# Router logits of one MoE layer: summed in four column quarters of TensorE, with the mean sums and ScalarE's root moved to later places in the tile's order

## The chip, the cores and the metric

The kernel runs on one core of one Trainium2 chip. The time is the device time of one execution in microseconds (us), and lower is better. Engines have names in the profile: PE is TensorE's matmuls, PEld its weight loads, DVE is VectorE, ACT is ScalarE, POOL is GpSimd and SP is the engine that issues most transfers. Each engine executes its own instructions in order, and they wait for one another through semaphores.

## The reference, cut to what matters

One encoder layer with 16 + 2048 tokens of 1024 numbers. Two head groups (window attention, and a convolution with LayerNorm and swish) are mixed by one output projection; after that comes a mixture of 32 experts of which each token takes 4.

```python
conv = silu(layer_norm(depthwise_conv(a * sigmoid(g))))
h = h + concat([attn, conv]) @ w_out
hn = rms_norm(h, norm2_g)
logits = hn @ router_w + router_b            # float32, 1024 -> 32
top_val, top_idx = top_k(logits, 4)
gates = softmax(top_val)
# ragged expert matmuls on the tokens sorted by expert, weighted by gates, added to h
```

The change lies wholly in the second and fourth line of this: the LayerNorm of the convolution group (its mean and variance over channels) and the router's logits.

## The kernel before, in words

The program has five stages one after the other: `project`, `attend`, `route`, `plan`, `experts`. The change is in `route`, which does everything between attention and the experts for 16 tiles of 128 tokens. On each engine it is a software pipeline written by hand: a list of pairs (lag, task), and at iteration i of the list each task is done for tile i - lag. `unrolled` (TensorE, GpSimd) and `pipeline` (the others, with a hardware loop in the middle) expand it. So the list of an engine is the order of its queue, and there are 25 iterations, i from 0 to 24.

On TensorE, iteration i holds: `project_left` (lag 6, the left 512 columns of the output projection, 24 matmuls in three parts high x high, high x low, low x high), `ranks` (lag 8, three small products for the tokens' places and the turned gates), `turn` (lag 7, eight transposes of the normed rows into `tp_ps`), `biases` (lag 8, gates x expert biases), `variance` (lag 2) and `mean` (lag 0, sums over the convolution's 512 channels by a matrix of ones), `project_right` (lag 6), and `router` (lag 7, eight float32 matmuls of `hnT` with the router's weights into 32 columns of `lg_ps`).

On ScalarE, iteration i holds `copy_gates` (9, L1185), `root_conv` (3, L1201, the square root of the variance), `copy_turned` (8, L1175, `tp_ps` to `hnT`), `split_high` (6, L1160), `square` (7, L1166 and the root L1169), `exponentials` (8, L1179), `square_conv` (1, L1191), `sigmoid_conv` (4, L1210) and, in the first six iterations, the rounding of the projection's weights. A function whose table isn't the active one has an ACT_TABLE_LOAD ahead of it; Copy and Square stand in any table, Sqrt, Exp and Sigmoid in one each.

On VectorE: `put_rows` and `add_biases` (9), `split_low` (6), `residual` (7, L1333), `centre` (1, L1418, subtracts the mean), `pick_top` (8, the four best logits), `norm_rows` (7), `weigh_top` (8, the gates, ending in L1378 `gate_parts`), `scale_conv` (3), `swish` (5).

The waits that tie these together for one tile: `residual` waits for the end of `project_right`; `square` on ScalarE for `residual`; `norm_rows` for the root; `exponentials` for `pick_top`, which waits for the router's logits; `weigh_top` for the exponentials; `ranks` for `weigh_top`; `copy_gates` for `ranks`; and `biases` for `copy_gates`. On the side of the convolution `square_conv` waits for `centre`, `root_conv` for `variance` and for a `mean` (both use bank `mv_ps`, L1198), `centre` for `mean`.

Of the kernel before, what the change touches and what calls it, by code (L numbers as in the profile page):

```python
# [23 lines left out]
ALU = mybir.AluOpType  # L24
ACT = mybir.ActivationFunctionType
# [3 lines left out]
P = 128  # L29
D = 1024  # L30
KD = D // P
# [901 lines left out]
def route(k):  # L933
# [4 lines left out]
    with ExitStack() as ctx:  # L938
        def sb(name, shape, dt=F32):
            return ctx.enter_context(nc.sbuf_tensor("route_" + name, shape, dt))  # L940

        def two(name, shape, dt=F32):
            return [sb(f"{name}{s}", shape, dt) for s in range(2)]
# [32 lines left out]
        hnT = sb("hnT", [P, KD, P])  # L976
        logits = sb("logits", [P, EXPERTS])
        best = two("best", [P, 8])
        best_i = sb("best_i", [P, 8], U32)
# [22 lines left out]

        w_loaded = [sem(f"w_loaded{kk}") for kk in range(KD)]
        w_high_ready = sem("w_high_ready")
# [29 lines left out]
        hn_turned = sem("hn_turned")  # L1034
        hnT_ready = sem("hnT_ready")
        router_ready = sem("router_ready")
        logits_taken = sem("logits_taken")
# [12 lines left out]
        vec_setup = sem("vec_setup")  # L1050
        root_ready = sem("root_ready")
        chain0, chain1, chain2 = sem("vec_chain_norm"), sem("vec_chain_pick"), sem("vec_chain_place")
# [4 lines left out]
        W_STEPS = [[], [0], [1, 2], [3, 4], [5, 6], [7]]  # L1057

        b_low = slice(2 * EXPERTS, 3 * EXPERTS)
        b_raw = x_t[0]  # L1060
        w_raw = h2 + hn + h2b + [hnT[:, :, :].rearrange("p k t -> p (k t)"), x_t[1]]

# [13 lines left out]
        with nc.Block() as block:  # L1076
# [69 lines left out]
            def _(act):  # L1146
# [25 lines left out]
                def copy_turned(t, par, m):  # L1172
                    act.wait_ge(hn_turned, t + 1)
                    wait(act, router_ready, t)
                    nc.scalar.activation(hnT[:, :, :], tp_ps[:, :, :], ACT.Copy).then_inc(hnT_ready, 1)  # L1175

                def exponentials(t, par, m):
                    act.wait_ge(best_ready, t + 1)
                    nc.scalar.activation(powers[par][:, :], best[par][:, 0:TOP], ACT.Exp, bias=neg_best[:, 0:1],  # L1179
                                         accum_out=power_sum[par][:, :]).then_inc(powers_ready, 1)  # L1180
# [33 lines left out]
                def weight_high(t, par, m):  # L1214
                    for kk in weights_at(t):
                        if kk % 2 == 0:
                            act.wait_ge(w_loaded[kk], 32 if kk < GROUP else 16)
                            nc.scalar.activation(w_high[:, kk, :], w_raw[kk][:, :], ACT.Copy).then_inc(w_high_ready, 1)

                pipeline(act, TILES, [(9, copy_gates), (3, root_conv), (8, copy_turned), (6, split_high), (7, square),  # L1220
                                      (8, exponentials), (1, square_conv), (4, sigmoid_conv), (0, weight_high)])

            @block.tensor
            def _(pe):
# [23 lines left out]
                def turn(t, par, m):  # L1248
                    pe.wait_ge(hn_ready, t + 1)

                    wait(pe, hnT_ready, t)
                    for kk in range(KD):
# [45 lines left out]
                def variance(t, par, m):  # L1298
# [4 lines left out]
                    for c in range(CC):  # L1303
# [3 lines left out]

                unrolled(pe, TILES, [(6, project_left), (8, ranks), (7, turn), (8, biases), (2, variance), (0, mean),
                                     (6, project_right), (7, router)])

            @block.vector
            def _(dve):
# [4 lines left out]
                nc.vector.tensor_copy(col[:, :], col_i[:, :])  # L1317
                nc.vector.tensor_copy(token[:, :], token_i[:, :])
                setup.after(nc.vector.memset(k.count[:, :], 0.0))

# [110 lines left out]
                def weight_parts(t, par, m):  # L1431
                    for kk in weights_at(t):
                        if kk % 2 == 1:
                            dve.wait_ge(w_loaded[kk], 32 if kk < GROUP else 16)
                            nc.vector.tensor_copy(w_high[:, kk, :], w_raw[kk][:, :]).then_inc(w_high_odd, 1)
# [4 lines left out]
                    if isinstance(t, int) and t == len(W_STEPS) - 1:  # L1440
# [599 lines left out]
```

## Time and profile before

| | us |
|---|---|
| median of three runs (3570.52 to 3572.58) | 3570.72 |
| the profiled execution, its own time | 3573.76 |
| its span, first to last instruction of the program | 3572.2 |
| of it: `route`, first matmul at 714.2 to last at 1028.1 | 313.9 |
| of it: the experts, after 1075 | about 2497 |

The profile is of one execution; its own time is 3.0 us above the median of the runs. Times of rows below count from the start of its span. A row of the timeline has the start, the length until its last instruction ends, and how many instructions of one kind it joins; a float32 matmul counts twice there, since it goes through the array in two passes. The end of a matmul's row lies some 0.2 us behind the moment at which TensorE goes on to the next, so the time that a group takes on TensorE is read from one row's start to the next row's start.

### The profile page before, as it was taken

What the parts mean: (1) busy time and instruction counts of PE and PEld (TensorE: products, weight loads), DVE (VectorE), ACT (ScalarE), POOL (GpSimd) and SP (SyncE); (2) the same over time, 40 slices, a digit from 0 to 9 for tenths busy, and PEclk for the clock granted to TensorE, in tenths of its full rate; (3) what the DMA queues carried; (4) which work ended last, traced back from release to release, by engine and by line L of the source; (5) the groups of instructions that cost most, each with busy time, mean ns of one, the idle gap of its engine ahead of it and who ended that gap; (6) DMA issues with size and microseconds to landing.
All of it is one profiled execution on the core that took longest, in us unless ns stands there. A gap on an engine that the chain in (4) does not pass through costs nothing.

```text
span 3572.2 us, 61467 instructions
## 1 busy us (share of the span) xinstructions
PE 3444.2 (96%) x22018; PEld 3063.9 (86%) x22018; DVE 2285.4 (64%) x3068; ACT 1628.6 (46%) x2336; POOL 859.0 (24%) x817
## 2 busy tenths in 40 slices
PE   8999989979949999999999999999999999999998
PEld 6777766668838999999999999899999999999997
DVE  2389988657755555555556666566666676676775
ACT  2222269856623333343444444444444454454454
POOL 0000034324422222222222232212222322322222
PEclk9999989989969999999999999999999999999999
DMA  3000000032224555555556666566667667667666
GB/s 114 24 18 24 1 25 0 1 101 101 96 87 152 165 165 160 166 169 170 172 180 184 187 192 194 176 212 211 212 199 236 215 214 237 215 214 233 216 217 192
DMA packets 385384, 539.82 MB, mean 151 GB/s; under 512 B 22386, under 2 KB 288627, under 8 KB 385236
## 3 DMA queue, kind: packets, MB, share of 16 engines
q1 hardware_dynamic: 356516, 454.56, 38.6%
q0 software_dynamic: 25712, 82.50, 10.0%
q10 hardware_dynamic: 3040, 1.14, 0.2%
q8 instruction: 82, 1.34, 0.2%
q14 instruction: 34, 0.28, 0.0%
HBM read 478.74 MB, written 59.38 MB: 151 GB/s over the span
## 4 chain that ended last, share of the span: by engine, by line
PE 69%; DMA 0%; issue 0%; DVE 0%; ACT 0%; POOLq 0%; POOL 0%; ACTq 0%
PE experts_gu_ps L1887 15%; PE experts_gu_ps L1886 15%; PE experts_gu_ps L1888 15%; PE experts_dn_ps L1902 8%; PE experts_dn_ps L1900 8%; PE experts_dn_ps L1901 8%; PE experts_xt_ps L1865 2%; DMA experts_xs<-hn_rows,experts_index 0%; DMA experts_index<-slot_list 0%; DVE experts_wl L1934 0%; ACT experts_wh L1801 0%; POOL experts_xs L1738 0%; POOLq L1594 0%; POOLq L1602 0%; DVE experts_xl L1942 0%
## 5 line engine op out<-in xcount | busy, mean ns | idle before, releaser
L1886 PE MATMUL experts_gu_ps<-experts_xh,experts_wh 128*128 128x256 f32 (+12 forms) x4096 | 1185.7, 289 | 4.6 <-issue 3.0
L1887 PE MATMUL experts_gu_ps<-experts_xl,experts_wh 128*128 128x256 f32 (+12 forms) x4096 | 1186.3, 290 | 0.0
L1888 PE MATMUL experts_gu_ps<-experts_xh,experts_wl 128*128 128x256 f32 (+12 forms) x4096 | 1185.5, 289 | 0.0
L1934 DVE TENSOR_TENSOR experts_wl<-experts_raw,experts_wh 128x2048 fp32r<-128x2048 f32 x388 | 1012.1, 2616 | 193.4 <-ACT experts_wh L1801 193.4
L1886 PEld LDWEIGHTS experts_gu_ps<-experts_xh,experts_wh 128*128 128x128 f32 x4096 | 779.9, 190 | 6.6 <-issue 5.4
L1887 PEld LDWEIGHTS experts_gu_ps<-experts_xl,experts_wh 128*128 128x128 f32 x4096 | 780.2, 190 | 1.2
L1888 PEld LDWEIGHTS experts_gu_ps<-experts_xh,experts_wl 128*128 128x128 f32 x4096 | 779.8, 190 | 0.0
L1801 ACT ACTIVATE experts_wh<-experts_raw 128x2048 fp32r<-128x2048 f32 x388 | 740.3, 1908 | 9.7 <-DMA experts_raw<-in_w_gate_up 9.5
L1968 DVE TENSOR_SCALAR experts_g_act<-experts_gu_ps,bias_gu 128x256 f32<-128x256 f32 (+1 forms) x256 | 137.9, 539 | 633.0 <-PE experts_gu_ps L1888 633.0
L1830 ACT ACTIVATE experts_sg<-experts_g_act 128x256 f32<-128x256 f32 (+1 forms) x256 | 118.3, 462 | 860.0 <-DVE experts_g_act L1968 860.0
L1900 PE MATMUL experts_dn_ps<-experts_wh,experts_ah 128*128 128x512 f32 x1232 | 491.4, 399 | 0.0
L1902 PE MATMUL experts_dn_ps<-experts_wh,experts_al 128*128 128x512 f32 x1232 | 481.8, 391 | 0.0
L1901 PE MATMUL experts_dn_ps<-experts_wl,experts_ah 128*128 128x512 f32 x1232 | 480.2, 390 | 0.0
L1751 POOL TENSOR_TENSOR experts_sg<-experts_g_act,experts_sg 128x256 f32<-128x256 f32 (+1 forms) x256 | 245.6, 959 | 905.9 <-ACT experts_sg L1830 779.6
L198 DVE SCALAR_TENSOR_TENSOR conv<-hc,taps,conv (+2 forms) x480 | 334.4, 762 | 6.0 <-issue 1.6
L1776 POOL DMA_INDIRECT out<-experts_y_rows,experts_kept x77 | 122.2, 1586 | 818.0 <-ACT experts_y_rows L1847 799.2
L1847 ACT ACTIVATE experts_y_rows<-experts_dn_ps,experts_kept 128x512 f32<-128x512 f32 x154 | 106.0, 689 | 388.1 <-PE experts_dn_ps L1902 388.1
L1902 PEld LDWEIGHTS experts_dn_ps<-experts_wh,experts_al 128*128 128x128 f32 x1232 | 231.2, 188 | 50.0
L1901 PEld LDWEIGHTS experts_dn_ps<-experts_wl,experts_ah 128*128 128x128 f32 x1232 | 231.8, 188 | 45.5
L1900 PEld LDWEIGHTS experts_dn_ps<-experts_wh,experts_ah 128*128 128x128 f32 x1232 | 231.6, 188 | 44.3
L448 PE MATMUL project_u_ps<-project_xT,project_w_in 128*128 128x256 f32 (+1 forms) x1152 | 252.0, 375 | 0.0
L448 PEld LDWEIGHTS project_u_ps<-project_xT,project_w_in 128*128 128x128 f32 x1152 | 217.1, 202 | 31.6 <-issue 6.7
(248 smaller groups left out, 3820.4 us busy)
## 6 DMA issues: line engine op xcount, KB each, us to landing
experts_raw<-in_w_gate_up SPq DMA_DIRECT2D x520, 512.0 KB, 4.4
experts_raw<-in_w_down SPq DMA_DIRECT2D x256, 512.0 KB, 4.7
project_x_rows<-in_x SPq DMA_DIRECT2D x16, 512.0 KB, 3.6
route_x_t<-in_x SPq DMA_DIRECT2D x16, 512.0 KB, 4.1
hn_rows<-route_hn SPq DMA_DIRECT2D x16, 512.0 KB, 2.9
out<-route_h2b SPq DMA_DIRECT2D x16, 512.0 KB, 2.6
project_w_in<-in_w_in SPq DMA_DIRECT2D x8, 896.0 KB, 8.8
hn_rows<-attend_zeros SPq DMA_DIRECT2D x3, 512.0 KB
```

Source lines behind the costliest of these rows:

```text
L198: return k.nc.vector.scalar_tensor_tensor(out=k.conv[:, c, ds(first, width)], in0=k.hc[:, c, ds(first + (1 + t), width)], scalar=k.taps[:, ...
L448: return nc.tensor.matmul(u_ps[:, c, half, 0:cols], w_in[:, kk, first:first + P], xT[par][:, kk, 0:cols], start=kk == 0, stop=kk == KD - 1)
L1751: pool.tensor_tensor(sg[f % 2][:, 0:width], g_act[f % 2][:, 0:width], sg[f % 2][:, 0:width], ALU.mult).then_inc(gs_ready, 1)
L1801: nc.scalar.activation(wh[c % 3][:, part * 4:part * 4 + 4, :], raw[of][:, :, :], ACT.Copy) \
L1886: nc.tensor.matmul(o, h[:, kk, at], xh[:, kk, 0:width], start=kk == 0, stop=False)
L1887: nc.tensor.matmul(o, h[:, kk, at], xl[:, kk, 0:width], start=False, stop=False)
L1888: mm = nc.tensor.matmul(o, lo[:, kk, at], xh[:, kk, 0:width], start=False, stop=kk == KD - 1)
L1900: nc.tensor.matmul(o, ah[:, f, at], h[:, f, :], start=f == 0, stop=False)
L1901: nc.tensor.matmul(o, ah[:, f, at], lo[:, f, :], start=False, stop=False)
L1902: mm = nc.tensor.matmul(o, al[:, f, at], h[:, f, :], start=False, stop=f == F - 1)
L1934: nc.vector.tensor_tensor(wl[c % 3][:, ks, :], raw[(2 * c + part) % 3][:, :, :], wh[c % 3][:, ks, :].bitcast(F32), ALU.subtract) \
L1968: nc.vector.tensor_scalar(g_act[f % 2][:, 0:width], gu_ps[:, f % 2, 0, 0:width], bias_gu[:, f, ds(e, 1)], LIMIT, ALU.add, ALU.min) \
```

## The change

1. The router. The eight matmuls with `hnT` as the loaded operand are replaced by eight with the router's weights as the loaded operand (128 rows, 32 columns), each placed in one of four 32-column quarters of the array; quarter j sums the products of parts j and j + 4 of the 1024 rows. The four partial sums, 4 x 32 logits by 128 tokens, go to `tp_ps[:, 0, :]`. ScalarE copies them into the first part of `hnT` (`copy_quarters`), and one matmul with a 128 x 32 matrix `fold` of ones and zeros adds the four and turns them into `lg_ps` (`router`). `fold` is made once on VectorE.
2. TensorE's order. `mean` stands between the quarters and their sum instead of ahead of `project_right`.
3. VectorE's order. `centre` stands behind `weigh_top` instead of behind `residual`.
4. ScalarE's order. `copy_quarters` stands behind `split_high`; `root_conv` stands behind `exponentials` instead of behind `copy_gates`.
5. The loads of `w_out` share one semaphore per step of `W_STEPS`, so that parts 1 and 2, 3 and 4, 5 and 6 wait for each other's transfers.

```diff
+        W_STEPS = [[], [0], [1, 2], [3, 4], [5, 6], [7]]
+        w_loaded = {}
+        for step in W_STEPS[1:]:
+            w_loaded.update(dict.fromkeys(step, sem(f"w_loaded{step[0]}")))
...
+        quarters = hnT[:, 0, :]
...
+                def copy_quarters(t, par, m):
+                    act.wait_ge(quarters_ready, t + 1)
+                    nc.scalar.activation(quarters, tp_ps[:, 0, :], ACT.Copy).then_inc(quarters_copied, 1)
...
-                pipeline(act, TILES, [(9, copy_gates), (3, root_conv), (8, copy_turned), (6, split_high), (7, square),
-                                      (8, exponentials), (1, square_conv), (4, sigmoid_conv), (0, weight_high)])
+                pipeline(act, TILES, [(9, copy_gates), (8, copy_turned), (6, split_high), (8, copy_quarters), (7, square),
+                                      (8, exponentials), (3, root_conv), (1, square_conv), (4, sigmoid_conv),
+                                      (0, weight_high)])
...
-                def router(t, par, m):
+                def router_quarters(t, par, m):
                     pe.wait_ge(hnT_ready, t + 1)
+                    for n in range(2):
+                        for j in range(4):
+                            kk = n * 4 + j
+                            mm = nc.tensor.matmul(tp_ps[j * EXPERTS:(j + 1) * EXPERTS, 0, :], rw[:, kk, :],
+                                                  hnT[:, kk, :], start=n == 0, stop=n == 1,
+                                                  tile_position=(0, j * EXPERTS))
+                    mm.then_inc(quarters_ready, 1)
+
+                def router(t, par, m):
+                    pe.wait_ge(quarters_copied, t + 1)
...
-                    for kk in range(KD):
-                        mm = nc.tensor.matmul(lg_ps[:, 0:EXPERTS], hnT[:, kk, :], rw[:, kk, :],
-                                              start=kk == 0, stop=kk == KD - 1)
-                    mm.then_inc(router_ready, 1)
+                    nc.tensor.matmul(lg_ps[:, 0:EXPERTS], quarters, fold[:, :], start=True, stop=True) \
+                      .then_inc(router_ready, 1)
...
-                unrolled(pe, TILES, [(6, project_left), (8, ranks), (7, turn), (8, biases), (2, variance), (0, mean),
-                                     (6, project_right), (7, router)])
+                unrolled(pe, TILES, [(6, project_left), (8, ranks), (7, turn), (8, biases), (2, variance),
+                                     (6, project_right), (7, router_quarters), (0, mean), (7, router)])
...
-                pipeline(dve, TILES, [(9, put_rows), (9, add_biases), (6, split_low), (7, residual), (1, centre),
-                                      (8, pick_top), (7, norm_rows), (8, weigh_top), (3, scale_conv), (5, swish),
+                pipeline(dve, TILES, [(9, put_rows), (9, add_biases), (6, split_low), (7, residual),
+                                      (8, pick_top), (7, norm_rows), (8, weigh_top), (1, centre), (3, scale_conv), (5, swish),
```

ScalarE, one iteration in the middle of `route`, before. It begins with the root of the convolution's variance (`deviation`); the list ends with the sigmoids, and the next instruction is the next iteration's `gateT`.

```order
L1201 ACT_TABLE_LOAD
L1201 ACTIVATE route_deviation<-route_mv_ps,eps 128x128
L1175 ACTIVATE route_hnT<-route_tp_ps 128x1024
L1160 ACTIVATE route_mixed_high<-qT 128x512
L1160 ACTIVATE route_mixed_high<-conv 128x512
L1166 ACTIVATE route_x_t,route_ss<-route_h 128x1024
L1169 ACTIVATE route_root<-route_ss,eps 128x1
L1179 ACT_TABLE_LOAD
L1179 ACTIVATE route_powers,route_power_sum<-route_best,route_neg_best 128x4
L1191 ACTIVATE route_side<-conv 128x512
L1210 ACT_TABLE_LOAD
L1210 ACTIVATE route_sig<-conv,route_shift,route_gain 128x128 x4
```

The same stretch of the changed kernel, from the copy of the quarters (L1188) to the next `gateT` (L1198); the copies of `tp_ps` and of the high parts stand ahead of it as before.

```order
L1188 ACTIVATE route_hnT<-route_tp_ps 128x128
L1175 ACTIVATE route_x_t,route_ss<-route_h 128x1024
L1178 ACT_TABLE_LOAD
L1178 ACTIVATE route_root<-route_ss,eps 128x1
L1192 ACT_TABLE_LOAD
L1192 ACTIVATE route_powers,route_power_sum<-route_best,route_neg_best 128x4
L1214 ACT_TABLE_LOAD
L1214 ACTIVATE route_deviation<-route_mv_ps,eps 128x128
L1204 ACTIVATE route_side<-conv 128x512
L1223 ACT_TABLE_LOAD
L1223 ACTIVATE route_sig<-conv,route_shift,route_gain 128x128 x4
L1198 ACTIVATE route_gateT<-route_lg_ps 96x128
```

The root of the variance now stands between the exponentials and the squares, and an iteration has four table loads instead of three: the root of the rows (L1178) needs one of its own.

VectorE, one iteration before, from the last products of the gates to the swish:

```order
L1377 CAST route_gate_parts<-route_gate 128x32
L1378 TENSOR_TENSOR route_gate_parts<-route_gate,route_gate_parts 128x32
L1423 RECIPROCAL route_deviation<-route_deviation 128x128
L1425 TENSOR_TENSOR conv<-conv,route_deviation 128x4x128
L1429 TENSOR_TENSOR conv<-conv,route_sig 128x4x128
```

And in the changed kernel, where L1445 is the subtraction of the mean:

```order
L1404 CAST route_gate_parts<-route_gate 128x32
L1405 TENSOR_TENSOR route_gate_parts<-route_gate,route_gate_parts 128x32
L1445 SCALAR_TENSOR_TENSOR conv<-route_mv_ps,conv 128x4x128
L1450 RECIPROCAL route_deviation<-route_deviation 128x128
L1452 TENSOR_TENSOR conv<-conv,route_deviation 128x4x128
L1456 TENSOR_TENSOR conv<-conv,route_sig 128x4x128
```

The subtraction has moved behind the gates; before it stood right behind the residual sum.

## Rows read from the trace of the kernel before

**Rows 1.** Timeline of TensorE, one tile in the middle (start, length, engine, line).

```profile
816.18 1.86 PE L1265 MATMUL route_lg_ps<-route_rw,route_hnT 128*128 128x32 f32 x16
817.88 0.48 PE L1231 MATMUL route_op_ps<-w_high,route_mixed_high 128*128 128x512 f32 x1
...
823.47 0.30 PE L1273 MATMUL route_lg_ps<-route_chosen,route_before 128*128 128x32 f32 x2
...
824.75 0.71 PE L1287 MATMUL route_gb_ps<-route_b_parts,route_gateT 96*128 96x512 f32 x2
...
826.19 1.06 PE L1295 MATMUL route_mv_ps<-conv,route_ones 128*128 128x128 f32 x8
827.01 0.48 PE L1231 MATMUL route_op_ps<-w_high,route_mixed_high 128*128 128x512 f32 x1
...
832.60 1.86 PE L1265 MATMUL route_lg_ps<-route_rw,route_hnT 128*128 128x32 f32 x16
```

**Rows 2.** Timeline of ScalarE, the same tile.

```profile
812.20 0.37 ACT L1201 ACTIVATE route_deviation<-route_mv_ps,eps 128x128 f32<-128x128 f32 x1
...
819.13 1.28 ACT L1179 ACT_TABLE_LOAD   x1
820.43 0.30 ACT L1179 ACTIVATE route_powers<-route_best,route_neg_best 128x4 f32<-128x4 f32 x1
...
820.72 0.61 ACT L1191 ACTIVATE route_side<-conv 128x512 f32<-128x512 f32 x1
821.36 1.28 ACT L1210 ACT_TABLE_LOAD   x1
822.65 1.65 ACT L1210 ACTIVATE route_sig<-conv,route_shift,route_gain 128x128 f32<-128x128 f32 x4
824.21 0.25 ACT L1185 ACTIVATE route_gateT<-route_lg_ps 96x128 fp32r<-96x128 f32 x1
```

**Rows 3.** Timeline of TensorE, ScalarE and VectorE, tile of iteration 19.

```profile
960.50 1.86 PE L1265 MATMUL route_lg_ps<-route_rw,route_hnT 128*128 128x32 f32 x16
963.13 1.28 ACT L1169 ACT_TABLE_LOAD   x1
966.44 1.28 ACT L1210 ACT_TABLE_LOAD   x1
968.09 0.68 DVE L1429 TENSOR_TENSOR conv<-conv,route_sig 128x512 f32<-128x512 f32 x1
968.22 0.41 PE L1273 MATMUL route_lg_ps<-route_chosen,route_before 128*128 128x32 f32 x2 [0.26 <-DVE route_gate_parts L1378]
969.29 0.26 ACT L1185 ACTIVATE route_gateT<-route_lg_ps 96x128 fp32r<-96x128 f32 x1
969.61 0.72 PE L1287 MATMUL route_gb_ps<-route_b_parts,route_gateT 96*128 96x512 f32 x2
```

**Rows 4.** Timeline of VectorE and ScalarE near the start of the stage.

```profile
735.60 0.69 DVE L1418 SCALAR_TENSOR_TENSOR conv<-route_mv_ps,conv 128x512 f32<-128x512 f32 x1 [1.10 <-ACT route_deviation L1201]
736.33 0.63 ACT L1191 ACTIVATE route_side<-conv 128x512 f32<-128x512 f32 x1 [0.83 <-DVE conv L1418]
```

**Rows 5.** Timeline of TensorE in attention: matmuls in two column halves, then transposes.

```profile
641.78 0.88 PE L833 MATMUL attend_o_ps<-attend_pT,attend_v_band 128*64 128x128 f32 x12
...
642.81 1.09 PE L816 MATMUL attend_pt_ps<-ident,attend_probs 128*128 128x128 f32 x8
```

**Rows 6.** Timeline of TensorE: first matmuls after a wait, and the tail of `route`.

```profile
769.58 0.47 PE L1231 MATMUL route_op_ps<-w_high,route_mixed_high 128*128 128x512 f32 x1 [1.41 <-DVE route_h L1333]
...
914.81 1.86 PE L1265 MATMUL route_lg_ps<-route_rw,route_hnT 128*128 128x32 f32 x16
...
1018.06 3.62 PE L1265 MATMUL route_lg_ps<-route_rw,route_hnT 128*128 128x32 f32 x16 [0.26 <-ACT route_hnT L1175]
...
2274.58 0.38 PE L1886 MATMUL experts_gu_ps<-experts_xh,experts_wh 128*128 128x256 f32 x1 [3.04 <-issue]
```

**Rows 7.** Stretches: busy times, granted TensorE clock, DMA share, GB/s.

```profile
783.34:914.81 131.47, 131.47 (x761) 1.00 0.28 97
...
2275.95:2279.36 3.41, 3.41 (x18) 3.41 (x17) 0.00 (x0) 0.00 (x0) 0.00 (x0) 0.50 0.69 129
2279.36:2282.70 3.34, 3.34 (x30) 3.34 (x29) 0.49 (x2) 0.00 (x0) 0.00 (x0) 1.00 0.00 0
```

More of the change, by code:

```diff
@@ L977, in route @@
         logits = sb("logits", [P, EXPERTS])
+        fold = sb("fold", [P, EXPERTS])
         best = two("best", [P, 8])
@@ L1001, in route @@
         mv_ps = ctx.enter_context(nc.psum_tensor("route_mv_ps", [P, 512], F32))
-        w_loaded = [sem(f"w_loaded{kk}") for kk in range(KD)]
+        W_STEPS = [[], [0], [1, 2], [3, 4], [5, 6], [7]]
+        w_loaded = {}
+        for step in W_STEPS[1:]:
+            w_loaded.update(dict.fromkeys(step, sem(f"w_loaded{step[0]}")))
+        w_parts = {kk: 16 * sum(N_KV if other < GROUP else 1 for step in W_STEPS if kk in step for other in step)
+                   for kk in range(KD)}
         w_high_ready = sem("w_high_ready")
@@ L1035, in route @@
         hnT_ready = sem("hnT_ready")
+        quarters_ready = sem("quarters_ready")
+        quarters_copied = sem("quarters_copied")
         router_ready = sem("router_ready")
@@ L1051, in route @@
         root_ready = sem("root_ready")
+        folded = sem("folded")
         chain0, chain1, chain2 = sem("vec_chain_norm"), sem("vec_chain_pick"), sem("vec_chain_place")
@@ L1056, in route @@
         w_conv = a["w_out"][0, ATTN:].rearrange("(c p) n -> c p n", p=P)
-        W_STEPS = [[], [0], [1, 2], [3, 4], [5, 6], [7]]
         b_low = slice(2 * EXPERTS, 3 * EXPERTS)
         b_raw = x_t[0]
+        quarters = hnT[:, 0, :]
         w_raw = h2 + hn + h2b + [hnT[:, :, :].rearrange("p k t -> p (k t)"), x_t[1]]
@@ L1216, in weight_high @@
                         if kk % 2 == 0:
-                            act.wait_ge(w_loaded[kk], 32 if kk < GROUP else 16)
+                            act.wait_ge(w_loaded[kk], w_parts[kk])
                             nc.scalar.activation(w_high[:, kk, :], w_raw[kk][:, :], ACT.Copy).then_inc(w_high_ready, 1)
-                pipeline(act, TILES, [(9, copy_gates), (3, root_conv), (8, copy_turned), (6, split_high), (7, square),
-                                      (8, exponentials), (1, square_conv), (4, sigmoid_conv), (0, weight_high)])
+                pipeline(act, TILES, [(9, copy_gates), (8, copy_turned), (6, split_high), (8, copy_quarters), (7, square),
+                                      (8, exponentials), (3, root_conv), (1, square_conv), (4, sigmoid_conv),
+                                      (0, weight_high)])
             @block.tensor
@@ L1251, in turn @@
                     wait(pe, hnT_ready, t)
+                    wait(pe, quarters_copied, t)
                     for kk in range(KD):
@@ L1263, in router @@
                     wait(pe, rank_taken, t)
-                    for kk in range(KD):
-                        mm = nc.tensor.matmul(lg_ps[:, 0:EXPERTS], hnT[:, kk, :], rw[:, kk, :],
-                                              start=kk == 0, stop=kk == KD - 1)
-                    mm.then_inc(router_ready, 1)
+                    if isinstance(t, int) and t == 0:
+                        pe.wait_ge(folded, 1)
+                    nc.tensor.matmul(lg_ps[:, 0:EXPERTS], quarters, fold[:, :], start=True, stop=True) \
+                      .then_inc(router_ready, 1)
                 def ranks(t, par, m):
@@ L1318, in _ @@
                 nc.vector.tensor_copy(token[:, :], token_i[:, :])
+                nc.vector.tensor_reduce(fold[:, :], k.ident[:, :].rearrange("p (j e) -> p e j", e=EXPERTS), AX_X, ALU.add) \
+                  .then_inc(folded, 1)
                 setup.after(nc.vector.memset(k.count[:, :], 0.0))
@@ L1433, in weight_parts @@
                         if kk % 2 == 1:
-                            dve.wait_ge(w_loaded[kk], 32 if kk < GROUP else 16)
+                            dve.wait_ge(w_loaded[kk], w_parts[kk])
                             nc.vector.tensor_copy(w_high[:, kk, :], w_raw[kk][:, :]).then_inc(w_high_odd, 1)
```

## The prediction

> **What bounds the kernel now.** I read the shares by stage first, then TensorE's timeline of `route`, then ScalarE's and VectorE's of the same tile. The change touches only `route`. For one tile I call E the moment at which TensorE has issued its last matmul of `project_right` and goes on; before, the router's row starts there.
>
> From E of iteration 9 to E of iteration 10 is 832.60 - 816.18 = 16.42 us [rows 1]. It splits without a gap: router 1.70, left half 5.59, ranks and transposes 1.28, biases and variance 1.44, mean 0.82, right half 5.59. Over eight tiles TensorE is busy in 131.47 of 131.47 us at a granted clock of 1.00, which is 2.4 GHz [rows 7]. So in iterations 8 to 15 TensorE is the bound, and a shorter router would look like a gain.
>
> How close is the next bound? The waits of a tile form a loop: E, residual, square, root, exponentials, gates, ..., `copy_gates`, `biases`, the next right half, the next E. `copy_gates` is the first task of ScalarE's next iteration, so everything ScalarE does in this one lies ahead of it. In rows 2 the engine works from the exponentials through the squares and the sigmoids straight into `gateT` at 824.21 = E + 8.03, with no idle time. What follows a `gateT` on TensorE can start 0.32 later (969.29 to 969.61) [rows 3], so ScalarE would let `biases` go at E + 8.35; they go at 824.75 = E + 8.57 [rows 1]. **ScalarE has 0.22 us to spare** in a tile, and this is the number on which the forecast rests.
>
> **The change part by part.**
>
> *Router on TensorE.* Sixteen passes in 1.70 us are 0.106 each [rows 1]. The sum by `fold` is one float32 matmul, two passes, 0.21. The quarters are not in the trace. Nearest row: attention's 16 passes in two column halves take 642.81 - 641.78 = 1.03 [rows 5]; eight waves of 0.106 are 0.85, so 0.18 lies around them. Four waves would be 0.43 + 0.18 = 0.61. Bounds: 0.61, and 1.70 if nothing overlaps. Halves do overlap, so I take 0.7, near the lower end. TensorE's own work per tile falls by 1.70 - 0.7 - 0.21 = 0.8 to 15.6 us. The copy of the quarters on ScalarE (like `gateT`, 0.25) starts about E + 0.9 and ends before the 0.82 of the mean does (E + 1.5), so TensorE doesn't wait for it while there are means. The logits come at about E + 1.7, as before. Without the mean (iterations 16 on) TensorE waits about half a microsecond there; that cover is gone, but what is late next is `ranks`, which waits for the gates anyway: 0.26 idle before it in iteration 19 [rows 3]. So nothing is gained or lost there.
>
> *Mean and centre.* `ranks` still comes about 7.3 after E on TensorE's side (0.7 + 0.82 + 0.21 + 5.59).
>
> *ScalarE.* The order shows two things. The root of the rows (L1178) gets a table load of its own, since the root of the convolution no longer stands ahead of it; and that root with its own load moves from a place where ScalarE was waiting to the stretch between E and `copy_gates`, which is the tight one. What that makes can be put together from rows. In iteration 19 of before there are already three loads: root's at 963.13, exponentials', and the next one at 966.44 = E + 5.94 [rows 3]. In the changed kernel at that place:
>
> - the load for the convolution's root, 1.30 until the next instruction starts (819.13 to 820.43) [rows 2], root starts at E + 7.24, takes 0.37 [rows 2];
> - the squares wait for `centre`, which now follows the gates on VectorE: their end in iteration 19 is 968.09 = E + 7.59 [rows 3]; squares start 0.73 after a `centre` does (735.60 to 736.33) [rows 4], so at E + 8.32, some 0.7 after the root was done;
> - squares 0.64, load 1.29, four sigmoids 1.56 (820.72, 821.36, 822.65, 824.21) [rows 2]: `gateT` at E + 11.81, `biases` at E + 12.13.
>
> From `biases` to the next E are 832.60 - 824.75 - 0.82 = 7.03 [rows 1], the mean no longer being there. **The tile takes 12.13 + 7.03 = 19.16 us instead of 16.42: 2.74 more.** TensorE, done with the transposes at E + 9.11 (iteration 19) [rows 3], stands for 3.0 us before `biases`. Queued behind the late `copy_gates` are the copy of the next `tp_ps` and `split_high`, which have until the next left half, over 5 us; GpSimd's shift and the scatters have slack too.
>
> A rule weighed against the row: after a load of 1.28 the next instruction starts at once [rows 2]. The Trainium skill, "ScalarE: Activation LUTs", section "What ACT_TABLE_LOAD costs", adds a drain and gives about 2.66 us for a switch. By that the two more loads in the loop would add another 2.7 per tile and the time would be near 3640. The row has no such drain.
>
> *How many tiles.* Iterations 8 to 15: 8 x 2.74 = 21.9. Iteration 16 has squares but no mean (19.16). Iteration 17 has no `centre` and no squares: load of the sigmoids at E + 7.63, sigmoids at 8.92, `gateT` at 10.48, `biases` at 10.80, period 17.83. Iteration 18 has no variance either (about 0.9 of the 1.44): 16.94. Together 53.93 against 960.50 - 914.81 = 45.69 [rows 3, 6]: 8.2. From iteration 19 on the tile has the same loads as before: nothing.
>
> *Start and tail.* Before the first right half and in iteration 7 a mean is no longer ahead: twice 0.82, once because it now covers part of the 1.41 that TensorE waited for the residual [rows 6]: -1.6. The last router, 3.62 long at the lower clock [rows 6], has nothing beside it: -0.8. `fold` is made while VectorE waits for the first mean, and a joined semaphore delays one cast behind a transfer for which the next instruction waited anyway: 0, at most a microsecond if that cover is gone.
>
> Sum of these: 21.9 + 8.2 - 1.6 - 0.8 = **27.7**.
>
> *The clock.* The new wait has a price of its own. A wait of 3.04 us before 2274.58 [rows 6] was followed by a stretch of 3.4 us at a granted clock of 0.50, that is 1.2 GHz, and then 1.00 again [rows 7]; after one of 1.41 [rows 6] the matmuls went on at full pace. The new wait of 3.0 (2.9 from the last modelled end) is near the first, and comes every tile. A stretch like that, filled with matmuls, costs half of 3.4 = 1.7; some of it can fall into the wait itself. I take 1.3 for each of the nine tiles with the long wait and nothing for iterations 17 and 18, where it is about 1.7: **11.7**. Bounds: 0, and 1.7 x 11 = 18.7. The Trainium skill, "TensorE: Matmul & The Clock Gate", section "HAM oscillation", says the same of loops with a wait in each round; the trace has it once.
>
> **Sum:** 27.7 + 11.7 = 39.4. Against the profiled execution's 3573.76 that is 3613.2; its time is 3.0 above the median of the runs, so a median near **3610**.
>
> **The rivals.**
>
> *No falls of the clock.* The loop is as above, but 2.9 us of waiting, with transposes before it, is too little. 3570.7 + 27.7 = 3598. For it: no row shows a wait of just this size. Against it: 3.04 did it.
>
> *More of both.* The quarters don't overlap (1.70): logits a microsecond later, the pick ends later, of which about 0.4 reaches the gates and so the squares, 9 x 0.4 = 3.6; and the clock stays low for longer after each wait, about 2.7 a tile rather than 1.3, 12 more. 3626.
>
> *Faster: TensorE stays the bound.* If ScalarE's chain were at least 3.5 us shorter than I put it together, so that `gateT` stood at or before E + 8.3, a tile would take 15.6: 8 x 0.8 = 6.4, with start and tail 2.4 more: 3562. It decides at one number, when `gateT` starts after E. For it: TensorE is busy throughout now. Against it: each term of the chain is a row, and with 0.22 to spare one load alone is too much.
>
> *No change that can be measured.* Half of the chain is absorbed and eats the 0.8: 3565 to 3578.
>
> **How the numbers follow.** Loop with falls of the clock: 0.53 (3610, its own range 3602 to 3621). Loop without: 0.25 (3598). More of both: 0.12 (3626). Faster: 0.06. No change: 0.04. The range reaches from 3592, below the second case, to 3624. A measurement of this kernel can tell about 0.2%, 7 us, from no change. Slower by more: 0.90, within: 0.04, faster by more: 0.06.
>
> **What would show it.** In the changed profile: TensorE idle before `biases` (L1312), released by ScalarE's L1198, about 3 us in nine tiles; E to E near 19.2, or 20 to 21 with the clock; four table loads of 1.28 in a tile of ScalarE, and a wait of 0.7 for VectorE's L1445 before the squares; granted clock below 1.00 in iterations 8 to 16; the quarters in 0.6 to 1.0 us, not 1.7. Wrong would be: `gateT` less than E + 9, or rounds of 16 us or less. The forecast fails above all if ScalarE gets through its chain in another order of waits than the list says, or if the clock holds.

## The result, and the profile after

| | before | after |
|---|---|---|
| median, us | 3571.06 (4 runs, 3570.52 to 3572.58) | 3619.65 (4 runs, 3618.66 to 3621.40) |
| profiled execution: time, span | 3573.76, 3572.2 | 3619.49, 3616.9 |

The ratio is 1.0136 with a 95% interval of 1.0123 to 1.0149: 48.6 us slower. The forecast was 3610, with a range of 3592 to 3624.

TensorE's timeline of one tile, the one in the middle of which the router now has two parts (start, length, line; compare [rows 1]):

```profile
783.30 0.64 PE L1278 MATMUL route_tp_ps<-route_hnT,route_rw 128*32 128x128 f32 x16
783.87 1.16 PE L1320 MATMUL route_mv_ps<-conv,route_ones 128*128 128x128 f32 x8
784.87 0.31 PE L1291 MATMUL route_lg_ps<-route_fold,route_hnT 128*128 128x32 f32 x2
785.01 0.48 PE L1245 MATMUL route_op_ps<-w_high,route_mixed_high 128*128 128x512 f32 x1
...
790.91 0.41 PE L1298 MATMUL route_lg_ps<-route_chosen,route_before 128*128 128x32 f32 x2
...
791.51 1.04 PE L1268 MATMUL route_tp_ps<-ident,route_hn 128*128 128x128 f32 x8
795.44 0.73 PE L1312 MATMUL route_gb_ps<-route_b_parts,route_gateT 96*128 96x512 f32 x2 [2.89 <-ACT route_gateT L1198]
...
804.08 0.64 PE L1278 MATMUL route_tp_ps<-route_hnT,route_rw 128*32 128x128 f32 x16
```

With E = 783.30, the quarters take 0.57 and the fold 0.14, and ranks start at E + 7.61. Then TensorE stands for 2.89 us before the biases, which start at E + 12.14. In the kernel before it did not stand there at all. The tile is 20.78 us long instead of 16.42.

ScalarE in the same tile (compare [rows 2]), with the two rows of VectorE that it waits for:

```profile
785.83 1.28 ACT L1178 ACT_TABLE_LOAD   x1
...
787.44 1.28 ACT L1192 ACT_TABLE_LOAD   x1
...
789.14 1.28 ACT L1214 ACT_TABLE_LOAD   x1
790.44 0.37 ACT L1214 ACTIVATE route_deviation<-route_mv_ps,eps 128x128 f32<-128x128 f32 x1
791.63 0.63 ACT L1204 ACTIVATE route_side<-conv 128x512 f32<-128x512 f32 x1 [0.83 <-DVE conv L1445]
792.28 1.28 ACT L1223 ACT_TABLE_LOAD   x1
793.58 1.65 ACT L1223 ACTIVATE route_sig<-conv,route_shift,route_gain 128x128 f32<-128x128 f32 x4
795.13 0.26 ACT L1198 ACTIVATE route_gateT<-route_lg_ps 96x128 fp32r<-96x128 f32 x1
```

```profile
790.67 0.19 DVE L1405 TENSOR_TENSOR route_gate_parts<-route_gate,route_gate_parts 128x32 fp32r<-128x32 f32 x1
790.90 0.69 DVE L1445 SCALAR_TENSOR_TENSOR conv<-route_mv_ps,conv 128x512 f32<-128x512 f32 x1
```

Four loads of 1.28 stand in the tile. The squares (L1204) wait 0.83 for the centre (L1445), which starts behind the last product of the gates (L1405). Then the load of the sigmoids and the four sigmoids run, and only then `gateT`.

Stretches of TensorE (length, busy, granted clock, DMA share, GB/s; compare [rows 7]): from the biases of this tile on, and then iterations 8 to 15 and 16 to 18 as wholes.

```profile
795.44:796.97 1.53, 1.53 (x11) 1.00 0.00 0
796.97:800.38 3.41, 3.41 (x10) 0.50 0.25 102
800.38:817.45 17.07, 14.02 (x88) 1.00 0.21 73
783.30:952.41 169.11, 143.22 (x777) 0.91 0.21 75
952.41:1009.24 56.83, 49.30 (x268) 0.94 0.24 84
```

The clock falls to 0.50 (1.2 GHz) for 3.41 us, here 1.5 us behind the wait and while TensorE is busy throughout, and it falls in every one of the iterations 8 to 15. They take 169.11 us where [rows 7] has 131.47. Iterations 16 to 18 take 56.83, where 914.81 to 960.50 was 45.69 [rows 3, 6].

### The profile page after: what moved, and what is told of

It reads as the page before. It is cut to its first block, busy times and chain, and to the rows that moved or that the text cites. A ratio compares the mean times of both kernels' runs of the same rounds, so it can differ in the third digit from the quotient of the medians.

```text
span 3616.9 us, 61560 instructions
## 1 busy us (share of the span) xinstructions
PE 3451.7 (95%) x22050; PEld 3053.5 (84%) x22050; DVE 2292.3 (63%) x3069; ACT 1647.7 (46%) x2363; POOL 850.7 (24%) x817
## 4 chain that ended last, share of the span: by engine, by line
PE 68%; DMA 0%; issue 0%; DVE 0%; ACTq 0%; ACT 0%; POOLq 0%
PE experts_gu_ps L1914 14%; PE experts_gu_ps L1913 14%; PE experts_gu_ps L1915 14%; PE experts_dn_ps L1929 8%; PE experts_dn_ps L1927 8%; PE experts_dn_ps L1928 8%; PE experts_xt_ps L1892 2%; DMA experts_index<-slot_list 0%; DMA experts_xs<-hn_rows,experts_index 0%; DVE experts_wl L1961 0%; ACTq L1716 0%; DVE experts_xl L1969 0%; ACT experts_xh L1834 0%; POOLq L1629 0%; POOLq L1759 0%
```

## Experiments

All times are medians. Each kernel ran with the kernel before on the same chip, and its interval is the ratio to that.

### Filling the wait with work

```diff
+                def fill(t, par, m):
+                    wait(pe, h2b_ready, t)
+                    for n in range(11 if t <= 8 else 5 if t <= 10 else 0):
+                        nc.tensor.matmul(gb_ps[:, 0:512], mixed_high[par][:, n % KD, :], w_high[:, n % KD, 0:512],
+                                         start=True, stop=True)
...
-                    (7, turn), (8, biases), (2, variance),
+                    (7, turn), (8, fill), (8, biases), (2, variance),
```

> The changed kernel, with 11 extra matmuls of 512 columns (5 from tile 9 on, none from 11 on) on TensorE between the transposes and the biases, in the time in which it waits for gateT; their products are overwritten by the biases, so nothing else changes and the work on TensorE only grows. Main theory (the falls of the clock are caused by the wait and cost some 17 to 19 us of the 49): granted clock 1.00 through all of route, biases to E back to about 7.0, a tile 19.2 us: 3601 us (3597 to 3606), faster than the changed kernel although it does more. Rival (the clock isn't the cause, the longer tile comes from the chain alone or the low clock from something else): 3620 or more. If the extra matmuls outlast the wait they would delay the biases and the time would lie between.

Measured: 3597.93 us, ratio 1.0072 (1.0055 to 1.0089). Its TensorE around the former wait, and its clock in iterations 8 to 15 and 16 to 18:

```profile
792.98 2.78 PE L1308 MATMUL route_gb_ps<-w_high,route_mixed_high 128*128 128x512 f32 x11
796.12 0.73 PE L1318 MATMUL route_gb_ps<-route_b_parts,route_gateT 96*128 96x512 f32 x2 [0.36 <-ACT route_gateT L1198]
...
783.97:939.19 155.22, 149.55 (x866) 1.00 0.23 82
939.19:992.99 53.80, 51.11 (x289) 1.00 0.25 89
```

The biases come at 796.12 - 783.97 = E + 12.15, so the chain is untouched, and the clock is 1.00. The kernel does more and is 21.7 us faster. In the rows the clock was worth 169.11 - 155.22 = 13.9 and 56.83 - 53.80 = 3.0, together 16.9. (The other 5 us of the medians lie outside these iterations: from the last biases to the end of TensorE's work the profiled executions differ among each other, 2528 us here, 2532 in the changed kernel, 2533 in the one before.) What is left against [rows 7] and the 45.69 is the chain alone: 155.22 - 131.47 = 23.8 and 53.80 - 45.69 = 8.1.

### The centre alone, in the kernel before

```diff
-                pipeline(dve, TILES, [(9, put_rows), (9, add_biases), (6, split_low), (7, residual), (1, centre),
-                                      (8, pick_top), (7, norm_rows), (8, weigh_top), (3, scale_conv), (5, swish),
+                pipeline(dve, TILES, [(9, put_rows), (9, add_biases), (6, split_low), (7, residual),
+                                      (8, pick_top), (7, norm_rows), (8, weigh_top), (1, centre), (3, scale_conv), (5, swish),
```

> The kernel before with one task of VectorE moved: the centre stands behind the weights of the gates, as in the changed kernel, instead of behind the residual. No quarters, no table load more, ScalarE's and TensorE's orders of before. Main theory (the loop through the gates, the centre, the squares and the sigmoids is what costs): in the kernel before the gates of a tile end 6.7 us after E, so the centre starts there, the squares 0.7 later at E + 7.4, and squares, load and sigmoids take 0.64 + 1.29 + 1.56: gateT at E + 10.9, biases at E + 11.2, and 7.85 to the next E, as the mean is ahead of the right half: a tile of 19.1 us, TensorE idle before the biases about 2.7 us, and the clock falls once per tile as it does in the changed kernel, 1.9 more: eight to nine tiles by 4.5, 3610 us (3600 to 3618). Rival (the clock holds at 2.7 us): 3594. Rival (the centre alone costs little, the root with its load behind the exponentials is what counts): 3575 or less.

Measured: 3613.23 us, ratio 1.0116 (1.0099 to 1.0133). One tile, from VectorE's centre over ScalarE to TensorE, and the stretch of iterations 8 to 15:

```profile
803.30 1.87 PE L1265 MATMUL route_lg_ps<-route_rw,route_hnT 128*128 128x32 f32 x16
...
809.96 0.68 DVE L1418 SCALAR_TENSOR_TENSOR conv<-route_mv_ps,conv 128x512 f32<-128x512 f32 x1
...
810.67 0.63 ACT L1191 ACTIVATE route_side<-conv 128x512 f32<-128x512 f32 x1 [2.73 <-DVE conv L1418]
...
814.17 0.26 ACT L1185 ACTIVATE route_gateT<-route_lg_ps 96x128 fp32r<-96x128 f32 x1
...
814.48 0.80 PE L1287 MATMUL route_gb_ps<-route_b_parts,route_gateT 96*128 96x512 f32 x1 [2.36 <-ACT route_gateT L1185]
...
782.65:950.22 167.57, 147.32 (x761) 0.91 0.22 76
```

Centre at E + 6.66, squares at E + 7.37, biases at E + 11.18: the forecast of the loop to 0.1 us. With no quarters and no additional load, one moved task of VectorE (point 3 of the change; it belongs to the LayerNorm in the first line of the reference) makes the kernel 41 us slower (3613.23 against 3572.47), most of what the whole change does. Granted clock over iterations 8 to 15 is 0.91, as in the changed kernel. It also measures what ScalarE had to spare: the squares start 2.83 us later than before (E + 7.37 instead of 820.72 - 816.18 = E + 4.54 [rows 2]) and the biases 2.61 later (E + 11.18 instead of 8.57), so 0.22 was taken up.

### ScalarE's root behind the root of the rows: a load less

```diff
-                                      (8, exponentials), (3, root_conv), (1, square_conv), (4, sigmoid_conv),
+                                      (3, root_conv), (8, exponentials), (1, square_conv), (4, sigmoid_conv),
```

> The changed kernel with ScalarE's convolution root moved from behind the exponentials to right behind the root of the rows: both take the square-root table, so a tile has three table loads instead of four; nothing else changes. Main theory (the loop runs through the gates, the centre behind them, the squares and the sigmoids; the root's own load only lies beside it): in the changed kernel's tile 8 the root ends and the centre ends at nearly the same time, so taking the root and one load away in front of the squares leaves the centre, which now follows the gates alone. The exponentials, the gates and the centre shift later by the root's 0.37 (the exponentials' load starts behind it), less what the centre no longer waits. gateT stays near E + 11.8, TensorE's idle time before the biases near 3 us, the clock still falls once per tile: 3618 us (3612 to 3624). In tiles 17 and 18, which have no centre or no squares, it gains about one load each. Rival (every table load on ScalarE is worth its 1.3 us wherever it stands): nine to eleven tiles shorter by 1.3, 3605 or less.

Measured: 3618.71 us, ratio 1.0129 (1.0112 to 1.0146): nothing gained. ScalarE's row in the tile that starts at 782.57:

```profile
791.02 0.63 ACT L1204 ACTIVATE route_side<-conv 128x512 f32<-128x512 f32 x1 [2.37 <-DVE conv L1445]
```

The squares start at E + 8.45 instead of E + 8.33. The 1.28 of the load that is gone has become waiting for the centre (2.37 instead of 0.83). As expected, iterations 17 and 18, which have no centre or no squares, get shorter (16.32 and 15.44 instead of 17.75 and 18.43); iterations 8 to 15 take 171.57 instead of 169.11. The rival, that every saved load is worth 1.3 us a tile, is out.

### The same, and the centre ahead of the gates' last step

```diff
-            (8, pick_top), (7, norm_rows), (8, weigh_top), (1, centre), (3, scale_conv), (5, swish),
+            (8, pick_top), (7, norm_rows), (1, centre), (8, weigh_top), (3, scale_conv), (5, swish),
```

> As the run with the root behind the root of the rows, and VectorE's centre also stands ahead of the gates' last step (between the scaling of the rows and the weights of the experts), so that the squares of the convolution no longer wait for the gates. Main theory: the chain from E is then root of rows, convolution root, load, exponentials, squares 0.64, load 1.29, four sigmoids 1.56, gateT: about E + 9.8, biases about E + 10.1, a tile of 17.2 us at full clock, TensorE idle before the biases about 0.8 us, and after so short a wait the clock stays at 1.00. 3571 + 9 x 0.8 + start and tail: 3580 us (3573 to 3588). Rival (the clock falls after any wait that comes in every tile): 17 more, 3597. Rival (the centre's place is worth nothing because the gates end at the same time anyway): as the run before, 3618.

Measured: 3580.63 us, ratio 1.0025 (1.0015 to 1.0034). TensorE's row in the tile from 801.24, and iterations 8 to 15:

```profile
811.33 0.73 PE L1312 MATMUL route_gb_ps<-route_b_parts,route_gateT 96*128 96x512 f32 x2 [0.55 <-ACT route_gateT L1198]
...
784.09:922.66 138.57, 129.38 (x777) 1.00 0.26 92
```

Biases at E + 10.09 (expected 10.1), a wait of 0.55, no fall of the clock. Moving the centre up by one place takes back 38 us: in the chain E + 12.25 became E + 10.09, in nine iterations about 19, and most of the rest came with the clock, which is at 1.00 again.

### Only the copy of the gates moved up, all four loads kept

```diff
-                pipeline(act, TILES, [(9, copy_gates), (8, copy_turned), (6, split_high), (8, copy_quarters), (7, square),
-                                      (8, exponentials), (3, root_conv), (1, square_conv), (4, sigmoid_conv),
-                                      (0, weight_high)])
+                pipeline(act, TILES, [(8, copy_turned), (6, split_high), (8, copy_quarters), (7, square),
+                                      (8, exponentials), (3, root_conv), (8, copy_gates), (1, square_conv),
+                                      (4, sigmoid_conv), (0, weight_high)])
```

> The changed kernel with one task of ScalarE moved: the copy of the turned gates stands between the convolution's root and its squares, thus ahead of the squares, the sigmoids' load and the four sigmoids, instead of behind them at the head of the next iteration. All four table loads stay, the quarters stay, VectorE's order stays. Main theory (what costs is which work stands between the gates and their copy, not the loads as such): biases no later than about E + 8.8, a tile of 16.0 to 16.3 us, no wait of over 1 us on TensorE, clock 1.00: 3568 us (3560 to 3576). Rival (the fourth table load and the root's move cost by themselves, 1.3 us or more per tile on an engine that is busy): 3605 or more. Rival (ScalarE becomes the bound by its sum of work, about 4 x 1.3 of loads and the rest): then it has no idle time in a tile and the tile is as long as its work, over 17 us.

Measured: 3569.42 us, ratio 0.9995 (0.9985 to 1.0005). A tile is 16.05 to 16.23 us. ScalarE now waits for TensorE (tile from 799.83) where TensorE had waited for it:

```profile
808.24 0.27 ACT L1198 ACTIVATE route_gateT<-route_lg_ps 96x128 fp32r<-96x128 f32 x1 [0.91 <-PE route_lg_ps L1302]
```

So it is not the number of loads that costs 49 us: all four are still there. Moving one small copy ahead of the squares, the fourth load and the sigmoids takes back all of the 49 us. On TensorE the ranks start at 807.45, 0.3 after the left half is issued: a small wait for the gates is left. Of the wanted gain of 6.4 in iterations 8 to 15 only 2.3 is there (129.14 instead of 131.47).

### A root without a purpose, so that the load lies where ScalarE waits

```diff
+                def warm_root(t, par, m):
+                    nc.scalar.activation(warm[:, :], k.eps[:, 0:1], ACT.Sqrt)
...
+                ... (6, split_high), (8, warm_root), (8, copy_quarters), (7, square), ...
```

The rest is as in the experiment before.

> As the run with the gates' copy ahead of the squares, and ScalarE does one small square root (of a constant, into a tile that nobody reads) behind the split of the high parts, while it would wait for TensorE: the load of the square-root table then lies there, and the root of the rows has none ahead of it. In the run with the gates first, ranks still began 0.31 us after the left half had been issued, which is a wait for the gates. Main theory: the gates come 1.3 us earlier in a tile, TensorE never waits for them, and the tile falls from 16.05 (16.23 in tiles 12 to 15) to TensorE's own work, 15.75; with 16 to 18 together 9 x 0.3 to 0.5 and about 1 more, 4 to 5 us under the run with the gates first: 3565 us (3561 to 3569). Rival (the work on TensorE already bounds that run, the small gap is not a wait): the same as it, 3569. Rival (the additional instruction and its load in front of the copy of the quarters delays those): 3571 or more.

Measured: 3561.10 us, ratio 0.9969 (0.9958 to 0.9980), **faster than both kernels**. In iterations 8 to 15 TensorE never waits, and the useless root's load lies in front of the next quarters:

```profile
783.03:908.07 125.04, 125.04 (x777) 1.00 0.29 102
...
828.04 1.28 ACT L1235 ACT_TABLE_LOAD   x1
```

A tile is 15.63 us, the 15.6 at which the prediction had put TensorE's own work, and the wanted gain of 0.8 a tile is there: 131.47 - 125.04 = 6.4. Another 3.6 comes in iterations 19 to 22, where the root's load was in the chain before too: the four take 53.97 instead of 57.56. The expectation, 3565 (3561 to 3569), had counted less from those iterations and 15.75 for a tile.

### The two halves of the change apart

The good order of ScalarE without quarters: the kernel before with the gates' copy ahead of the squares, the useless root, and the centre behind the weights.

```diff
+                pipeline(act, TILES, [(8, copy_turned), (6, split_high), (8, warm_root), (7, square),
+                                      (8, exponentials), (3, root_conv), (8, copy_gates), (1, square_conv),
+                                      (4, sigmoid_conv), (0, weight_high)])
```

> The kernel before, its router of sixteen passes and TensorE's order untouched, with ScalarE's order of the run before it (gates' copy ahead of the squares, the small square root behind the split) and VectorE's centre behind the weights. It has the better order of ScalarE without the quarters. Main theory: before, TensorE is busy throughout tiles 8 to 15, so 16.42 stays 16.42; only the tiles without means could gain a little: 3570 us (3567 to 3572). What the quarters themselves are worth is then its difference to the run with quarters: 0.67 a tile, about 5 us. Rival (the order of ScalarE is what gives the gain of the runs with the gates first, the quarters are worth nothing): 3565.

Measured: 3568.08 us, ratio 0.9992 (0.9983 to 1.0001). By the rows it gains in iterations 19 to 22 alone: 54.81 instead of 57.56.

The quarters without the new orders: the changed kernel with `mean` ahead of `project_right`, `root_conv` second in ScalarE's list, `centre` behind `residual`.

```diff
-                                     (6, project_right), (7, router_quarters), (0, mean), (7, router)])
+                                     (0, mean), (6, project_right), (7, router_quarters), (7, router)])
```

> The quarters, their copy and fold alone: TensorE's mean stands ahead of the right half as before, and the orders of ScalarE (but for the copy of the quarters) and VectorE are those of before. Main theory: TensorE's work per tile falls by 1.70 - 0.57 - 0.14 and about 0.4 of waiting for the copy, to about 15.8, but ScalarE had only 0.22 us to spare and now has the copy of the quarters too: gateT goes early by little, the biases wait for it, and a tile gains 0.2 at most: 3568 us (3565 to 3571), with most of that from the tail, where the last router has nothing beside it. No wait of over 1 us, clock 1.00. Rival (TensorE is the bound, so each tile gains what TensorE's work does, 0.6): 3562. Rival (quarters as such are harmful, part of the 49 us): over 3575.

Measured: 3571.66 us, ratio 1.0000 (0.9991 to 1.0009), just outside the range that was expected (3565 to 3571). Iterations 8 to 15 of the first, then of the second with its fold in the tile from 816.67:

```profile
783.02:914.48 131.46, 131.46 (x761) 1.00 0.27 97
```

```profile
784.08:915.11 131.03, 126.94 (x777) 1.00 0.28 97
...
816.67 0.64 PE L1277 MATMUL route_tp_ps<-route_hnT,route_rw 128*32 128x128 f32 x16
817.72 0.41 PE L1290 MATMUL route_lg_ps<-route_fold,route_hnT 128*128 128x32 f32 x2 [0.40 <-ACT route_hnT L1188]
818.15 0.47 PE L1244 MATMUL route_op_ps<-w_high,route_mixed_high 128*128 128x512 f32 x1
```

Each half alone gains next to nothing in iterations 8 to 15 (0.0 and 0.4), and both together 6.4. The quarters next to their fold take 818.15 - 816.67 = 1.48 instead of 1.70, since TensorE stands and waits for ScalarE's copy. The right half behind them takes 5.69 instead of 5.59, so that 0.12 of a tile is left, and the residual's later start in iterations 12 to 15 takes that too (16.45 to 16.49). My expectation, 0.2 a tile at most, had about the right size there for a wrong reason, ScalarE's 0.22: the biases go at E + 8.35 without a wait for it, and the bound is TensorE's own queue with its wait for the copy of the quarters. That the mean between the parts, which covers that copy, makes the quarters pay, and that ScalarE's order lets it, is argued from these rows; no run has the mean's new place and the quarters with the old orders of the other engines.

### A semaphore for each of two parts of the weights

In the kernel with the useless root, parts 1 and 2 get a semaphore each.

```diff
+        w_loaded[2] = sem("w_loaded2")
...
+        w_parts[1] = w_parts[2] = 16 * N_KV
```

> As the run with the small square root, but parts 1 and 2 of the output projection's weights have a semaphore each, as before the change, instead of one for both. Main theory: VectorE's cast of part 1 no longer waits for part 2's transfer (722.8 instead of 727.3), the next centre, at 731.5 in the changed order, comes 0.4 to 1.0 earlier, and so does everything after it at the start of the stage: 0.5 us less than the run with the joined semaphores, which the time can hardly tell but the trace can (first quarters at 783.3 or earlier instead of 783.8). Rival (the transfers of that time set the start anyway): the first quarters where they were.

Measured: 3559.00 us, ratio 0.9966 (0.9954 to 0.9978), in time not to be told from 3561.10. VectorE's cast of part 1 with the joined semaphore, and with its own:

```profile
726.99 0.69 DVE L1466 CAST w_high<-route_h 128x1024 fp32r<-128x1024 f32 x1 [4.92 <-DMA route_hn<-in_w_out]
```

```profile
722.28 0.69 DVE L1468 CAST w_high<-route_h 128x1024 fp32r<-128x1024 f32 x1 [0.92 <-DMA route_h<-in_w_out]
```

The first left half starts 1.5 earlier (752.56 instead of 754.07), of which 0.5 is attention, which ended that much earlier in that execution. About 1 us is left for the semaphore, by one execution of each; 0.5 had been expected. So the cast was not hidden by a transfer that it awaited anyway: it waited for the next part's.

## Why the prediction came out, step by step

- **The bound and ScalarE's 0.22 us to spare**: right. In the changed kernel the place of the gates' copy alone decides 50 us, in the kernel before the place of the centre alone decides 41, and there the spare time comes out as 0.22 again.
- **The chain to the biases**: E + 12.13 forecast, E + 12.14 in the first tile. One link was named incompletely: the centre waits for the gates and, through its semaphore, for the convolution's root (L1444), and both end at E + 7.5. The runs show which of the two matters: take the load away and nothing is gained, then move the centre too and 38 us come back.
- **The chain over all tiles**: 21.9 + 8.2 forecast, 23.8 + 8.1 measured with the clock at 1.00. Iterations 8 to 11 take 19.21 (19.16 forecast). Iterations 12 to 15 take 19.6: the residual starts at E + 0.27 instead of 0.10 there, and the gates and the centre slip further. These four are the iterations that ScalarE and VectorE do in their hardware loop, and in the kernel before the residual starts 0.17 later in the same four (E + 0.37 instead of 0.20), where the slack hid it and a tile took 16.45 instead of 16.42. The prediction multiplied one tile by eight and left this out. That the loop's own instructions cause it is not shown.
- **The quarters**: the row shows 0.57 for 0.7, and 0.14 for the fold's 0.21. Two small costs were missing: the right half takes 5.69 instead of 5.59 ahead of the quarters, and the mean behind them 1.00 instead of 0.82. Biases and variance take 1.36 instead of 1.44, as the mean no longer follows them. The small misses cancel (-0.20, +0.10, +0.18, -0.08), and it is by this luck that a tile of 15.63 in the kernel with the useless root, where TensorE never waits, meets the forecast 15.6. The ranks come at E + 7.61, not 7.3, since they wait 0.3 for the gates; that lay inside the long wait. The Trainium skill, "TensorEngine Tiling (Array Packing)", section "Key Properties", says that a change of the tiling mode drains TensorE. By that rule a small cost at each of the two changes is what one expects, and the two rows agree with it; they don't show the cause.
- **The clock**: the step that was mis-sized. That it falls in each of these tiles was right. I took 1.3 for each of nine tiles and nothing for iterations 17 and 18, 11.7. It is 13.9 for iterations 8 to 15 (1.74 each) and 3.0 for 16 to 18, 16.9 in all. I had let part of each fall go into the wait. In iterations 8 to 11 it begins only 0.6 to 1.5 us behind the wait, so that half of 3.41 is lost nearly whole, and in one later iteration it lasts 6.8. Iteration 18 had a fall behind a wait of 1.43, for which I had put nothing. The bound of 18.7 was kept.
- **The load without a drain**: right. The root starts 1.30 after each load (789.14 to 790.44), and 3640 was too high.
- **The start**: -1.6 forecast, 0 measured (783.30 against 783.34). Both means do save 0.8. Against it stand 0.6 from attention's end, which varies, about 0.6 because the first left half ran longer at the low clock (7.9 instead of 7.2), and 0.4 or more from the joined semaphore, which I had put at nothing.
- **The tail**: -0.8 forecast. From the last router's start to the last biases it is 6.65 instead of 8.80, so -2.15. The last router took 3.62 at the lower clock [rows 6], and I had used the saving at full clock for it. The clock has a part in this too: at the last quarters of the changed kernel it had returned (0.99 over 1066.61 to 1068.00). In the kernel with the quarters alone it had not (0.50), and there the same stretch is 7.57, 1.2 less than before. Iterations 19 to 22, put at nothing, take 0.2 less (57.37 instead of 57.56).

The sum by rows to the last biases is 31.9 + 16.9 - 2.4 = 46.4, the same as 1073.26 - 1026.86. The 9.7 us between forecast and median are 5.2 of clock, 1.8 of chain, 1.6 of the start, less 1.5 of the tail and of iterations 19 to 22, and some 2.5 that have nothing to do with the change: 3.0 had been taken off because the profiled execution of before lay above its median, while that of after lies at its own, and 0.5 less passes behind the last biases. The misses of clock, chain and start all went one way and together stayed inside the range.

## What to carry to other kernels

Before a task is moved behind another on an engine, follow what waits for it all the way round to the task ahead of which it now stands: the centre was off the path that sets a tile's time where it stood, and in the loop once it stood behind the gates. Table loads and even useless instructions cost nothing where their engine waits, and up to their whole length in the stretch that the others wait for, so count them by stretch, not by tile. And when a new wait comes in every tile of a loop of matmuls, price the clock with it, and test that price by filling the wait.

## What the runs showed of the hardware

- Waits of 2.35 to 2.73 us before the biases, in the kernel with only the centre moved, came with a fall of the clock in every one of iterations 8 to 16 (0.91 over the first eight). Waits of 0.54 to 0.68 there, with others of 0.4 to 0.7 before the ranks, gave none (1.00). One of 1.43 came in two iterations of the changed kernel: behind the first, no fall; behind the second, one at about 1001.8. I had expected less from waits under 3 us. The Trainium skill, "TensorE: Matmul & The Clock Gate", section "HAM oscillation", describes loops that fall in each round; the traces here agree that it comes every round, and show it with waits of 2.35 to 3.14.
- Eleven more matmuls in each of these waits made the kernel faster, by 21.7 us (3597.93 against 3619.65).
- Sixteen float32 passes in four column quarters take 0.57 us from the first to the next instruction, where sixteen over the whole array take 1.70. The two differ in more than the quarters: the former load 32 columns and stream 128, the latter load 128 and stream 32. Eight passes over the whole array that stream 128, the mean, take 0.82 [rows 1].
